# The four adaLN weight parts of a hybrid layer loaded without a ring, the first one ahead of x

### What does this kernel compute?

```python
# x (1, 1024, 1024), c (1, 1024), w_ada (1024, 6144), w_in (1024, 5640)
cond = jax.nn.silu(c)
mod = (cond @ w_ada[l] + b_ada[l])[:, None, :]
sh1, sc1, gt1, sh2, sc2, gt2 = jnp.split(mod, N_MOD, axis=-1)
h = rmsnorm(x, norm1_g[l]) * (1.0 + sc1) + sh1      # needs sh1 and sc1 alone
proj = h @ w_in[l]                                   # the first big product
...                                                  # attention, DeltaNet, merge, feed-forward
```

### What was edited?

Each part has a semaphore and a place of its own. Parts 0 and 1 stay in adab; parts 2 and 3 go to `ada_raw`, which lies at the addresses of act_hi and act_lo, two blocks of each, those that are written only once that part has been used. Part 0 is loaded ahead of x. Rows 5, 6 and 7 are no longer scaled: TensorE takes them raw, against a column of the condition (cs) in place of ones. Part 0's sum stands ahead of all evacuations of x on VectorE, and ScalarE takes two of the eight evacuations. TensorE does modulation 0 ahead of the diagonals, then ten small matmuls whose result isn't read (`beat`), step 0, modulations 1 and 2, step 1, modulation 3, steps 2 and 3.

```diff
+        with ExitStack() as st:
+            ada_raw = sbin(st, "ada_raw", [P, 2, KT, S])
         act_hi = sb("act_hi", [P, KT, S], F32R)
...
-        ada_in = [sem("ada_in0"), sem("ada_in1")]
+        ada_in = [sem(f"ada_in{n}") for n in range(4)]
...
+        def ada_parts(n):
+
+            if n < 2:
+                return [(0, adab[:, n])]
+            return [(4 * e, ada_raw[:, e, 2 * n:2 * n + 2, :].rearrange("p a (b c) -> p (a b) c", c=512))
+                    for e in range(2)]
+
+        def ada_row(n, k):
+
+            k0, t = ada_parts(n)[0 if n < 2 else k // 4]
+            return t[:, k - k0, :]
+
+        ACT_X = (3, 6)
...
             def load_ada(n):
 
-                if n >= 2:
-                    sp.wait_ge(mod_mm, n - 1)
                 for e, col in enumerate((SH1 * P, SC1 * P)):
-                    sp.dma_start(adab[:, n % 2, :, e * 256:(e + 1) * 256],
-                                 w_ada_v[:, :, col + n * 256:col + (n + 1) * 256]).then_inc(ada_in[n % 2], 16)
-
-            for t in range(4):
+                    for k0, dst in ada_parts(n):
+                        sp.dma_start(dst[:, :, e * 256:(e + 1) * 256],
+                                     w_ada_v[:, k0:k0 + dst.shape[1], col + n * 256:col + (n + 1) * 256])\
+                            .then_inc(ada_in[n], 16)
+
+            load_ada(0)
+            for t in range(NT):
                 load_x(t)
-            for t in range(4, NT):
-                load_x(t)
-            load_ada(0)
...
-            pool.wait_ge(cs_ready, 1)
-            for n in range(4):
-                pool.wait_ge(ada_in[n % 2], 32 * (n // 2 + 1))
-                pool.tensor_scalar(adab[:, n % 2, 7, :], adab[:, n % 2, 7, :], cs[:, 7:8], None, ALU.mult)\
-                    .then_inc(row7_ready, 1)
...
+            def modulation(n):
+
+                pe.wait_ge(ada_in[n], ada_count(n))
+                pe.wait_ge(asum_ready, n + 1)
+                if n:
+                    pe.wait_ge(mod_ready, n)
+                for q in range(4):
+                    col = 8 * (q // 2) + 2 * n + q % 2
+                    for k in range(5, KT):
+                        pe.matmul(gps[:, col:col + 1], ada_row(n, k)[:, q * P:(q + 1) * P], cs[:, k:k + 1],
+                                  start=(k == 5), stop=False)
+                    ins = pe.matmul(gps[:, col:col + 1], asum[:, n % 2, q * P:(q + 1) * P], ones[:, 0:1],
+                                    start=False, stop=True)
+                ins.then_inc(mod_mm, 1)
+
+            def beat(count):
+
+                for _ in range(count):
+                    pe.matmul(aT[:, 0:P], ones[:, :], ident[:, :], start=True, stop=True)
+
+            pe.wait_ge(cs_ready, 1)
+            pe.wait_ge(vecT_ready, 2)
+            modulation(0)
             pe.wait_ge(diag_ready, 1)
             for t in range(NT):
                 ins = pe.matmul(aS[:, t * P:(t + 1) * P], ones[:, :], dg0[:, t, :], start=True, stop=True)
             ins.then_inc(rb_mm, 1)
-            pe.wait_ge(vecT_ready, 2)
+            beat(10)
             pe.wait_ge(xt_read, NT)
             pe.wait_ge(wlo_ready, 2)
-            for n in range(4):
...
-                if n:
-                    units01(n - 1)
+            units01(0)
+            modulation(1)
+            modulation(2)
+            units01(1)
+            modulation(3)
+            units01(2)
             units01(3)
...
+                if t in ACT_X:
+                    act.wait_ge(xt_mm, t + 1)
+                    act.wait_ge(xt_read, t)
+                    act.activation(xT0[:, :, t * P:(t + 1) * P], ps[t % 2][:, :].rearrange("p (k q) -> p k q", k=KT),
+                                   ACT.Copy).then_inc(xt_read, 1)
-            def ada_rows(n):
-
-                act.wait_ge(ada_in[n % 2], 32 * (n // 2 + 1))
-                for k in (5, 6):
-                    act.activation(adab[:, n % 2, k, :], adab[:, n % 2, k, :], ACT.Copy, scale=cs[:, k:k + 1])\
-                        .then_inc(rows56_ready, 1)
...
+            ada_sum(0)
             for t in range(NT):
-                evac_x(t)
+                if t not in ACT_X:
+                    if t - 1 in ACT_X:
+                        dve.wait_ge(xt_read, t)
+                    evac_x(t)
...
             dve.wait_ge(xt_read, NT)
-            ada_sum(0)
             split_lo(0)
             split_lo(1)
...
             for n in range(4):
-                if n < 3:
-                    ada_sum(n + 1)
+                if n == 1:
+                    ada_sum(1)
+                    ada_sum(2)
+                if n == 2:
+                    ada_sum(3)
                 dve.wait_ge(mod_mm, n + 1)
```

More of the change, by code:

```diff
@@ L278, in hybrid_layer @@
         vec_in, rel_in, misc_in = sem("vec_in"), sem("rel_in"), sem("misc_in")
-        ada_in = [sem("ada_in0"), sem("ada_in1")]
+        ada_in = [sem(f"ada_in{n}") for n in range(4)]
         xr_in = [sem(f"xr_in{n}") for n in range(4)]
-        cs_ready, row7_ready, rows56_ready = sem("cs_ready"), sem("row7_ready"), sem("rows56_ready")
+        cs_ready = sem("cs_ready")
         consts_ready, ext_ready, ext_stored = sem("consts_ready"), sem("ext_ready"), sem("ext_stored")
@@ L521, in out_bank, with ada_count @@
             return pm[2 * h + b // 2][:, half(b % 2)]
+        def ada_parts(n):
[7 more added lines that the diff above has]
+        ACT_X = (3, 6)
+        def ada_count(n):
+            return 32 if n < 2 else 64
         block = ctx.enter_context(nc.Block())
@@ L1199, in _ @@
             ins.then_inc(rb_mm, 1)
-            pe.wait_ge(vecT_ready, 2)
+            beat(10)
             pe.wait_ge(xt_read, NT)
             pe.wait_ge(wlo_ready, 2)
-            for n in range(4):
-                pe.wait_ge(asum_ready, n + 1)
-                pe.wait_ge(row7_ready, n + 1)
-                pe.wait_ge(rows56_ready, 2 * n + 2)
-                if n:
[L1209 to L1219, removed]
-                    units01(n - 1)
+            units01(0)
[4 more added lines that the diff above has]
+            units01(2)
             units01(3)
@@ L1653, in _ @@
                     .then_inc(ss_ready, 1)
-            def ada_rows(n):
-                act.wait_ge(ada_in[n % 2], 32 * (n // 2 + 1))
-                for k in (5, 6):
-                    act.activation(adab[:, n % 2, k, :], adab[:, n % 2, k, :], ACT.Copy, scale=cs[:, k:k + 1])\
-                        .then_inc(rows56_ready, 1)
-            act.wait_ge(cs_ready, 1)
-            ada_rows(0)
+                if t in ACT_X:
[3 more added lines that the diff above has]
+                                   ACT.Copy).then_inc(xt_read, 1)
             act.wait_ge(misc_in, 32)
@@ L1667, in _ @@
             for n in range(4):
-                if n < 3:
-                    ada_rows(n + 1)
                 for k in (2 * n, 2 * n + 1):
@@ L2090, in ada_sum @@
             def ada_sum(n):
-                dve.wait_ge(ada_in[n % 2], 32 * (n // 2 + 1))
+                dve.wait_ge(ada_in[n], ada_count(n))
                 dst = asum[:, n % 2, :]
-                ch.link(dve.tensor_scalar(dst, adab[:, n % 2, 0, :], cs[:, 0:1], None, ALU.mult))
+                ch.link(dve.tensor_scalar(dst, ada_row(n, 0), cs[:, 0:1], None, ALU.mult))
                 for k in range(1, 5):
-                    ins = dve.scalar_tensor_tensor(dst, adab[:, n % 2, k, :], cs[:, k:k + 1], dst,
-                                                   ALU.mult, ALU.add)
+                    ins = dve.scalar_tensor_tensor(dst, ada_row(n, k), cs[:, k:k + 1], dst, ALU.mult, ALU.add)
                     if k < 4:
```

### Where does the old version spend its time?

How to read it: one execution, slowest core, us unless ns; L and a number is a source line. 1 busy time by engine, 2 the same in 40 slices (tenths; PEclk the granted TensorE clock), 3 DMA queues, 4 the chain that set the end, 5 groups by cost and what they waited for, 6 DMA issues and landing times.

```text
span 1698.1 us, 23715 instructions
## 1 busy us (share of the span) xinstructions
PE 1630.6 (96%) x8195; PEld 1344.5 (79%) x8195; DVE 988.2 (58%) x1425; ACT 567.1 (33%) x1058; POOL 276.9 (16%) x288
## 2 busy tenths in 40 slices
PE   5999979999999999999899998999999999999996
PEld 5887868888778787878688887888888888888886
DVE  6667656676554544445554379867666766334323
ACT  4325331222224444434312135333333333323312
POOL 1107570110110101010000011332223220000000
PEclk7899999999999999999999999999999999999998
DMA  7836646547632424251646321322222223644402
GB/s 235 260 89 205 215 145 190 166 145 210 182 115 91 132 67 148 68 162 37 213 153 213 109 87 42 108 74 79 94 86 74 74 86 128 221 172 136 149 25 99
DMA packets 223811, 224.45 MB, mean 132 GB/s; under 512 B 17994, under 2 KB 189131, under 8 KB 223755
## 3 DMA queue, kind: packets, MB, share of 16 engines
q1 hardware_dynamic: 216698, 198.29, 37.4%
q0 software_dynamic: 7056, 25.43, 3.9%
HBM read 163.13 MB, written 60.56 MB: 132 GB/s over the span
## 4 chain that ended last, share of the span: by engine, by line
PE 74%; DVE 6%; issue 2%; DMA 2%; ACT 1%; SPq 0%; DVEq 0%; ACTq 0%
PE pm L1536 22%; PE pm L1550 14%; PE pd L1400 11%; PE pm L1152 9%; PE ps L1152 5%; PE sc L1353 2%; PE tT L1376 2%; PE tT L1365 2%; DMA a_raw<-in_w_ada_dram 2%; DVE a_raw L2292 1%; PE pm L1448 1%; PE gps L1291 1%; DMA w_raw<-in_w_in_dram 1%; PE pm L1490 1%; PE gps L1311 1%
## 5 line engine op out<-in xcount | busy, mean ns | idle before, releaser
L1152 PE MATMUL ps<-act_hi,w_hi 128*128 128x512 f32 x464 | 158.2, 423 | 1.5 <-DVE est L2177 1.5
L2075 DVE TENSOR_TENSOR w_lo<-w_raw,w_hi 128x1024 fp32r<-128x1024 f32 x61 | 75.2, 1234 | 143.8 <-ACT w_hi L1640 132.8
L1152 PE MATMUL ps<-act_lo,w_hi 128*128 128x512 f32 x464 | 147.5, 400 | 0.0
L1152 PE MATMUL ps<-act_hi,w_lo 128*128 128x512 f32 x464 | 145.9, 396 | 0.0
L1550 PE MATMUL pm<-act_hi,w_hi 128*128 128x512 f32 x352 | 137.2, 390 | 0.0
L1550 PE MATMUL pm<-act_hi,w_lo 128*128 128x512 f32 x352 | 137.0, 389 | 0.0
L1550 PE MATMUL pm<-act_lo,w_hi 128*128 128x512 f32 x352 | 136.9, 389 | 0.0
L1536 PE MATMUL pm<-act_hi,w_hi 128*128 128x512 f32 x320 | 125.4, 392 | 4.7 <-DVE act_lo L2512 3.8
L1536 PE MATMUL pm<-act_lo,w_hi 128*128 128x512 f32 x320 | 125.1, 391 | 0.0
L1536 PE MATMUL pm<-act_hi,w_lo 128*128 128x512 f32 x320 | 125.1, 391 | 0.0
L1400 PE MATMUL pd<-act_hi,w_hi 128*128 128x512 f32 x256 | 111.7, 436 | 0.0
(11 more groups left out here) (357 smaller groups left out, 3469.3 us busy)
## 6 DMA issues: line engine op xcount, KB each, us to landing
w_raw<-in_w_in_dram SPq DMA_DIRECT2D x45, 512.0 KB, 5.9
w_raw<-in_w_ffn_in_dram SPq DMA_DIRECT2D x44, 512.0 KB, 3.8
h_raw<-h_d SPq DMA_DIRECT2D x36, 512.0 KB, 3.5
a_raw<-in_w_ada_dram SPq DMA_DIRECT2D x32, 512.0 KB, 5.3
w_raw<-in_w_ffn_out_dram SPq DMA_DIRECT2D x44, 256.0 KB, 3.9
h_d<-hid SPq DMA_DIRECT2D x21, 512.0 KB, 2.9
adab<-in_w_ada_dram SPq DMA_DIRECT2D x8, 1024.0 KB, 7.8
pk_d<-pk SPq DMA_DIRECT2D x8, 768.0 KB, 3.7
```

The costliest lines, as they stand in the source:

```text
L1152: ins = pe.matmul(dst[:, cols], wt[:, ds % 2, k, :], at[:, cols], start=(first and n == 0), stop=(last and n == 2))
L2075: dve.tensor_tensor(w_lo[:, ds % 2], w_raw[:, ds % NR], w_hi[:, ds % 2].bitcast(F32), ALU.subtract)\
```

### How long did it take before?

| what, in the trace of before | us |
|---|---|
| TensorE busy over the span | 1630.6 (96%) |
| last tile of x being turned, start | 18.90 |
| part 0 of w_ada landed | 24.86 |
| one sum over rows 0 to 4, VectorE | 0.49 + 3.42 |
| part 1, part 2 landed (seen at the first reader) | 34.30, 47.78 |
| granted clock of TensorE, 20 to 30, 30 to 40, 40 to 50 | 0.66, 0.60, 0.50 |
| granted clock, 50 to 70, 70 to 80, 80 to 120 | 0.84, 0.85, 1.00 |

### Did it help?

The edit hardly moved the run time (-0.18%).

| | before | after |
|---|---|---|
| median, 20 runs each | 1705.16 us | 1701.26 us |
| lowest to highest | 1698.42 to 1707.32 | 1697.79 to 1706.05 |
| ratio to before | 1 | 0.9982 (95% interval 0.9975 to 0.999), or 3.1 us (1.7 to 4.3); the medians differ by 3.9 |

The single profiled execution of after has a span of 1701.3 us, 3.2 us more than the one of before. Both lie inside the spread of their kernels, so the two spans say nothing of the change; the stretch up to 110 us, where the change acts, does.

What follows compares the result with a forecast made beforehand. TensorE was taken to bound the kernel from the first projection matmul; from 38 us, steps and modulations summed to 74 to 78, mean 76, against 81.77, about 6 us gained: 1697 us, 8 times in 10 between 1690 and 1703.

Steps and rivals of the forecast that it cites:

- the start: Stretch up to the first projection matmul: with part 0 ahead of x, diagonals at 30.3 us, that matmul near 38, some 9 earlier.
- step 0 at 5.4 to 8 us: First unit step on TensorE, begun at the first projection matmul near 38 us: said to take 5.4 to 8 us.
- steps behind a modulation at 7.2: Unit steps on TensorE that follow a modulation: 7.2 us each, against 5.4 for one not behind a modulation.
- modulation 3 at 3.5: Single modulation on TensorE between steps 1 and 2: 3.5 us, the time of one modulation at full clock.
- the last step at 5.4: Step 3 on TensorE, not behind a modulation: 5.4 us, the last term of the sum to 74 to 78.
- The loads without a ring: Loads of parts 1 to 3: said to land before their sums are wanted; no size given.
- two modulations 7.2 to 9: Modulations 1 and 2 in a row on TensorE behind step 0: 7.2 to 9 us together.
- The row of 3.5 us at full clock: Time of one modulation on TensorE in the kernel before, 69.14 - 65.65 = 3.5 us.
- the strong way to the other side: Clock stays at half through steps 0 and 1 and the modulations, eats the 9 us: about 1706 us; slower: 0.05.
- the ten small matmuls: Ten extra matmuls on TensorE: said to fall into a wait; no size given.
- the rest of the kernel only shifts: Everything behind the two interleaved units, bound by TensorE: only shifts, with about 6 us gained ahead of it.

### Why was the prediction right in its direction and wrong in its size?

The forecast was 1697 us against 1703.4, some 6 us gained; measured was 1701.3 against 1705.2, a ratio of 0.9982 (0.9975 to 0.999), or 3.1 us. The side was right, the size twice too large. The main cause of the small gain is TensorE's clock, which fell to half in two modulations of one-column matmuls that now follow each other: of a forecast lead of about 6 us at 80 us, 2.2 were there.

- Right in its times, not in its working: the start. Part 0 ahead of x was said to move the diagonals to 30.3 us and the first projection matmul to about 38; they came at 30.72 and 38.56, against 24.86 and 46.75 before. But the diagonals were said to come later by the 6 us of the load less the 3.9 us of a sum, which gives 27.0 and not 30.3. The sum had stood behind the diagonals, so it could not bring them forward: they moved by 5.9 us, and what was saved lies behind them (7.8 us from the diagonals to the first projection matmul, instead of 21.9).
- Right: step 0 at 5.4 to 8 us (5.56, from 8.24), steps behind a modulation at 7.2 (7.51 and 7.16), modulation 3 at 3.5 (3.49), the last step at 5.4 (5.44). The loads without a ring did land in time: VectorE had no wait for one ahead of the sums of parts 1 to 3 (39.53, 43.07 and 54.11 us).
- Wrong, the term that failed: "two modulations 7.2 to 9". This was the time forecast for modulations 1 and 2 behind step 0. They took 5.00 + 6.83 = 11.8 us. The row of 3.5 us at full clock was that of a single modulation right behind a dense step, which ends before the clock falls. With a second one behind it, the clock fell at 46.5 us, in the middle of the first, and modulation 2 ran wholly at half: 6.83 us, nearly twice 3.5. The granted clock was 1.00 in 40 to 45 us, 0.65 in 45 to 50, 0.50 in 50 to 60. Such a fall of the clock had been named only as the strong way to the other side, not put into the sum. With 11.8 in place of the middle of that range, 8.1, the sum ends at 79.7 instead of 76; measured was 79.55, against 81.77 before. That it fits so closely is partly luck: step 0 was 1.1 us shorter than the middle of its range, while the start was 0.6 us later and the step behind the two modulations 0.3 longer than said.
- Shown by the opposite: with the same weight loads and as many matmuls, but 128 equal columns instead of one in modulations 1 to 3, the clock stayed at 1.00, the two modulations took 8.0 us, step 3 ended at 72.85 and the kernel was 9.2 us faster than before (ratio 0.9946, 0.9932 to 0.9959), not 3.1. Waits for sums or loads can't be the cause: TensorE waited 0.35 us between the two modulations in either kernel. The same columns in the kernel before were not run.
- The reordering brought nothing by itself up to 80 us: with modulation 1 back ahead of step 0 and all else as changed, step 0 began at 44.93 instead of 38.56, and the evacuation behind step 3 stood at 79.55 against 79.75; the whole kernel had a ratio to before of 0.9965 (0.995 to 0.998), no worse than the changed one's 0.9982 (0.9975 to 0.999). What brought the lead at 80 us is part 0 loaded ahead of x: with its load, its sum and its modulation back in their old places that evacuation stood at 82.10, near the 81.97 of before. Yet that kernel's ratio was 0.9962 (0.9946 to 0.9977), so loading part 0 first shows no gain in the whole time. What these two kernels gained over before may come from the loads without a ring, which both kept, or in part from noise; no run took the loads without a ring alone.
- Too little said of the ten small matmuls: they do fall into a wait, but they also bring the clock back, which stood at half over the diagonals (0.50 in 30 to 35 us) with them and without. Without them TensorE idled 4.05 us, began step 0 at half clock and took 7.3 us for it instead of 5.6.
- Incomplete: "the rest of the kernel only shifts". Near 105 us ScalarE had waited 4.14 us, last for a 0.5 MB store of GpSimd that took 14.0 us to land; with SyncE's two large stores issued 8 to 11 us earlier it took 9.4 us, ScalarE's wait became 2.88 us, for TensorE, and the lead grew to 3.5 us. That the earlier issue is the cause is argued, not shown.

The Trainium skill, "TensorE: Matmul & The Clock Gate", Part 1, says that the clock follows how busy the engine has recently been, with 1.2 GHz as the state of an idle engine and 2.4 GHz that of a busy one. The fall behind idle time agrees: in the kernel before, the granted clock went from 1.00 in 10 to 20 us to 0.68 in 20 to 25, where TensorE worked for 0.14 us, and the 16 matmuls on the diagonals that followed took 3.79 us, as they did at a granted clock of 0.50 in the changed kernel (3.78). Two rows here differ, and the measurement decides: in the first 10 us the granted clock was 1.00 with 0.43 us of TensorE work, and in 50 to 55 us of the changed kernel it was 0.50 while the records show the engine busy for 5.00 us of 5.00 with one-column matmuls.

Open is how much of a lead at 80 us reaches the end; the cause above is shown for the stretch up to 80 us, and for the whole time only by the kernel with 128 columns. Read from VectorE's split of the same unit's weights in single traces, the lead over the kernel before (us) is:

| near | after | no small matmuls | wide ones added | order back | part 0 back | 128 columns |
|---|---|---|---|---|---|---|
| 80 us | 2.2 | -0.9 | -4.5 | 2.4 | -0.1 | 8.9 |
| 237 us | 4.0 | 0.2 | -3.2 | 4.3 | 1.8 | 7.0 |
| 286 us | 1.1 | 0.5 | -0.3 | 2.3 | 1.4 | 6.6 |
| 504 us | -1.3 | -1.1 | -1.8 | -0.6 | -0.3 | 5.0 |
| by the ratios of all runs | 3.1 | 1.7 | 0.7 | 6.0 | 6.5 | 9.2 |

The single trace of before is a lucky one (span 1698.1, where its 20 runs have a median of 1705.16), which may be why all leads shrink against it by 504 us. But the spread among the kernels shrinks as well, between 237 and 286 us and with the kernel of 128 columns left out from 7.5 to 2.6 us, in a stretch where the chain that ended last runs through loads of 512 KB that take about 8 us to land. The kernel with 128x512 matmuls put between the thin ones, 4.5 us late at 80 us, was not slower than before, and the one with part 0 back behind x, level at 80 us, was 6.5 us faster than before. Which transfers absorb a late start there was not isolated; for the leads of the changed kernel (3.5 us) and of the one with 128 columns (6.7 us, both near 110 us) the measured 3.1 and 9.2 us agree within 2.5.

### What carries over to other kernels?

Before one-column or otherwise thin matmuls are moved next to each other, take their price at half clock once their run grows longer than in the trace at hand; a row at full clock behind a dense stretch is good for one such run only, and even one makes the dense step behind it slower (7.2 us instead of 5.4 here). Where such matmuls can't be avoided, giving the same weights more (equal) columns cost TensorE no time here and held the clock, while wide matmuls put between thin ones were paid on top. And a transfer that leaves earlier may pay in a place far behind: look for waits on other transfers that share the DMA engines with it. A lead in one stage is not yet time saved: here the kernel that was level with before at 80 us ended 6.5 us faster.

### What did the runs show of the hardware?

- A modulation's 16 matmuls took 3.49 us at full clock with one column, and 3.49 us with 128 columns (58.38 to 61.87 us), weight loads included: the columns came at no cost.
- The clock did not come back in 14 us (47.8 to 61.5) of a mix of one-column matmuls with six pairs of 128x512 ones in between; in the dense step that followed, pairs of matmuls took 0.62 us again from 64.93 us on.
